# Layer 1's input projections: twelve gate tiles as six pairs in Strassen's form, the latents' tiles last

## The edit

Twelve of the sixteen gate tiles are taken in six pairs. The two tiles of a pair, the two halves of the 1024 inputs and the two halves of the 1032 columns make a 2x2 by 2x2 block product, computed with seven block products in place of eight (Strassen's form in Winograd's ordering). One block product is four input tiles by 516 columns: 4 x 3 x 2 = 24 matmuls of 258 columns. Four sums of x halves (`t`) are formed and split once; four sums of weight halves are formed per pair. The stationary part of each product is rounded on ScalarE (`p_hi`) and its low part made on GpSimd (`p_lo`), up to six products ahead. VectorE joins the products from PSUM. The order of the tiles changes as well: two gates, the rotary key's tile, the six pairs, then key latents, query latents and the last two gates. The weights of the attention's first units are split before the last tile's. `x` moves to memory of its own and is multiplied by its gains in place, on GpSimd.

```diff
+STD_TILES = (N_Z, N_Z + 1, 6, 4, 5, 0, 1, 2, 3, N_MIN - 2, N_MIN - 1)
+PAIR_BANK = (0, 2, 6, 4)
+PRODUCTS = ("p1", "p2", "p5", "p3", "p6", "p7", "p4")
...
     def gpsimd(pool):
...
+        for k in range(KT):
+            pool.wait_ge(x_lo, k + 1)
+            pool.wait_ge(x_sq, k + 1)
+            nc.gpsimd.tensor_scalar(x[:, k, :], x[:, k, :], g.gains[:, k:k + 1], 1.0, ALU.mult, ALU.mult).then_inc(x_gained, 1)
+        round_std(2)
+        rest_std(2)
+        for q in range(n_products):
+            pool.wait_ge(p_rounded, q + 1)
+            slot = q % N_PROD
+            nc.gpsimd.tensor_tensor(p_lo[slot][:], source(q), p_hi[slot][:].bitcast(F32), ALU.subtract).then_inc(p_split, 1)
+        for i in range(3, N_STD - 1):
+            round_std(i)
+            rest_std(i)
         for unit in UNITS[:N_AHEAD]:
             split_unit(nc, pool, g.hw, unit)
+        round_std(N_STD - 1)
+        rest_std(N_STD - 1)
...
     def vector(dve):
...
+        def t_add(n):
...
+            one, other = {1: (x[:, upper, late], x[:, upper, early]), 3: (x[:, lower, late], x[:, upper, late]),
+                          2: (x[:, lower, late], t_sum[1][:]), 4: (x[:, lower, early], t_sum[2][:])}[n]
+            nc.vector.tensor_tensor(t_sum[n][:], one, other, ALU.subtract).then_inc(t_summed, 1)
...
+        def join(p):
...
+            done("p2")
+            dve.wait_ge(p1_kept, p + 1)
+            stored(0)
+            add(c11, p1[:], "p2")
+            made("c11")
+            scaled(c11, early)
+            weight_sums(p + 1, (1, 2, 4))
+            done("p6")
+            stored(1)
+            add(u2[:], p1[:], "p6")
+            made("u2")
+            add(c22, u2[:], "p5")
+            made("u4")
+            add(c12, c22, "p3")
+            made("c12")
+            scaled(c12, late)
+            weight_sums(p + 1, (3,))
+            done("p7")
+            add(c22, c22, "p7")
+            made("c22")
+            scaled(c22, late)
+            add(c21, u2[:], "p7")
+            done("p4")
+            made("u3")
+            add(c21, c21, "p4")
+            made("c21")
+            scaled(c21, early)
...
+        dve.wait_ge(x_gained, KT)
+        t_add(1)
         dve.wait_ge(s_made, 3)
...
+        scale(0), scale(1)
+        weight_sums(0, (1, 2))
+        t_add(2), t_add(3), t_add(4)
+        t_low(1)
+        weight_sums(0, (4,))
+        scale(2)
+        t_low(2), t_low(3)
+        weight_sums(0, (3,))
+        t_low(4)
+        for p in range(N_PAIRS):
+            join(p)
...
+        scale(8)
+        add_z(3, 0)
+        invert(0, 6)
+        for j in range(4):
+            normal(j)
+        low(0), low(1)
+        scale(9)
+        low(2), low(3)
+        scale(10)
 
     def tensor(pe):
...
+        def product(p, i):
...
+            pe.wait_ge(p_split, q + 1)
...
+            for k in range(KH):
+                wh, wl = p_hi[i][:, k * P:(k + 1) * P], p_lo[i][:, k * P:(k + 1) * P]
+                for n, (wt, xt) in enumerate(((wh, x_hi_of), (wh, x_lo_of), (wl, x_hi_of))):
+                    for c in range(2):
+                        mm = nc.tensor.matmul(out[:, c, :], wt, xt[:, k, c * QW:(c + 1) * QW],
+                                              start=k == 0 and n == 0,
+                                              stop=k == KH - 1 and n == 2)
+            mm.then_inc(p_done, 1)
...
+        std_job(2)
+        for p in range(N_PAIRS):
+            for i in range(N_PROD):
+                product(p, i)
+        std_job(3), std_job(4), std_job(5)
+        pe.wait_ge(z_added, z_adds_of_keys)
+        square_sums(0, 4)
+        std_job(6), std_job(7), std_job(8)
+        std_job(9, range(KH))
+        pe.wait_ge(z_added, z_adds_of_queries)
+        square_sums(3, 0)
+        std_job(9, range(KH, KT))
+        std_job(10)
```

More of the change, by code:

```diff
@@ L282, in mla_in @@
     stat = sb("a_stat", [P, 2, NT + 1])
+    u2 = sb("a_u2", [P, HALF])
+    quarter = KH * HALF * 4
+    x_at = 6 * quarter
+    x = at("a_x", [P, KT, TOK], x_at)
+    t_at = {1: 0, 3: 2 * quarter, 2: 4 * quarter, 4: x_at}
+    t_hi = {n: at(f"a_t{n}_hi", [P, KH, HALF], o, R32) for n, o in t_at.items()}
+    t_lo = {n: at(f"a_t{n}_lo", [P, KH, HALF], o + quarter, R32) for n, o in t_at.items()}
+    t_sum = {n: at(f"a_t{n}_sum", [P, KH, HALF], o + quarter) for n, o in t_at.items()}
+    slot_at = [x_at + KT * TOK * 4 + 4096 * i for i in range(2)] + [root_at + 4096 * i for i in range(2)] + \
+              [x_at + 2 * quarter + 4096 * i for i in range(3)]
@@ new lines, in mla_in @@
+    p_hi = [at(f"a_p{i}_hi", [P, KH * P], o, R32) for i, o in enumerate(slot_at)]
+    p_lo = [at(f"a_p{i}_lo", [P, KH * P], o + 2048, R32) for i, o in enumerate(slot_at)]
+    p1 = at("a_p1", [P, HALF], slot_at[1] + 4096)
+    pair_raw = [at(f"a_pair_raw{u}", [P, 2, D], w_at + u * 2 * D * 4) for u in range(2)]
+    sums = at("a_sums", [P, 4, KH * P], w_at + 4 * D * 4)
+    s_buf = {1: sums[:, 2, :], 2: sums[:, 3, :], 3: sums[:, 0, :], 4: sums[:, 1, :]}
+    low_z = at("a_low_z", [P, 4, TOK], g.cq_at - g.low + 4 * TOK * 4)
@@ L283, in mla_in @@
+    low_squares = at("a_low_squares", [P, 4, TOK], g.cq_at - g.low)
+    key_z = at("a_key_z", [P, TOK], slot_at[6] + 4096)
+    key_squares = at("a_key_squares", [P, 2, TOK], room)
+    kr_part = at("a_kr_part", [ROPE, TOK], slot_at[0])[:]
+    z = [low_z[:, j, :] for j in range(4)] + [stage[:, j, :] for j in range(2)] + [key_z[:]]
+    z_squares = [low_squares[:, j, :] for j in range(4)] + [key_squares[:, j, :] for j in range(2)]
     diag = stage[:].rearrange("p v n -> p (v n)")[:, 0:(NT + 1) * P].rearrange("p (t n) -> p t n", n=P)
-    x_squares = [z[:, k, :] for k in range(N_Z)] + [root[:, 1, :]]
+    x_squares = [(stage[:, 0, :], stage[:, 1, :], root[:, 1, :])[k % 3] for k in range(KT)]
@@ L290, in mla_in @@
+    raw_in = [sem(f"a_raw_in{u}") for u in range(2)]
+    w_summed, p_rounded, p_split, p_done = sem("a_w_summed"), sem("a_p_rounded"), sem("a_p_split"), sem("a_p_done")
+    p1_kept, joined = sem("a_p1_kept"), sem("a_joined")
     job_read = sem("a_job_read")
@@ L345, in x_square, with t_high, product_high, gate @@
         def x_square(k):
+            if k >= 3:
+                act.wait_ge(x_added, max(k - 3, 1))
             nc.scalar.activation(x_squares[k], x[:, k, :], ACT.Square).then_inc(x_sq, 1)
+        def t_high(n):
+            act.wait_ge(t_summed, 4 if n == 4 else n)
+            nc.scalar.activation(t_hi[n][:], t_sum[n][:], ACT.Copy).then_inc(t_rounded, 1)
+        def product_high(q):
+            if q >= n_products:
+                return
+            p, i = q // N_PROD, q % N_PROD
+            if PRODUCTS[i] in ("p1", "p2", "p4"):
+                act.wait_ge(raw_in[p % 2], 32 * (p // 2 + 1))
+            else:
+                act.wait_ge(w_summed, 4 * p + SUM_NO[{"p5": 1, "p6": 2, "p7": 3, "p3": 4}[PRODUCTS[i]]])
+            if p:
+                act.wait_ge(p_done, q - N_PROD + 1)
+            elif i >= 4:
+                act.wait_ge(t_summed, 4)
+            nc.scalar.activation(p_hi[i][:], source(q), ACT.Copy).then_inc(p_rounded, 1)
+        def gate(h):
+            v = h % 2
+            nc.scalar.activation(stage[:, v, :], stage[:, v, :], ACT.Silu).then_inc(silu, 1)
+            act.wait_ge(silu, h + 1)
+            nc.scalar.dma_start(g.gate_dram[h], stage[:, v, 0:SEQ]).then_inc(gate_out[v], 16)
+            nc.scalar.activation(g.gate_s[:, h, :], stage[:, v, SEQ:TOK], ACT.Copy).then_inc(gate_kept, 1)
+        def std_gate(h):
+            act.wait_ge(job_read, STD_AT[N_Z + h] + 1)
+            gate(h)
+        def z_square(j):
+            act.wait_ge(job_read, STD_AT[j] + 1)
+            nc.scalar.activation(z_squares[j], z[j], ACT.Square).then_inc(z_sq, 1)
+        def roots(first, f, width):
+            for c in range(3):
+                act.wait_ge(ss_done, first + c + 1)
+                nc.scalar.activation(root[:, f, c * CH:(c + 1) * CH], ps[:, 3 + 4 * ((first + c) % 2), 0:CH],
+                                     ACT.Sqrt, scale=1.0 / width, bias=g.eps[:]).then_inc(ss_root, 1)
+        def z_high(j):
+            act.wait_ge(z_norm, LATENTS.index(j) + 1)
+            dst, src = (g.cqh[:, j, :], z[j]) if j < 4 else (g.ckvh[:, j - 4, :], z[j][:, 0:SEQ])
+            nc.scalar.activation(dst, src, ACT.Copy).then_inc(z_hi, 1)
         x_high(0)
@@ L370, in scalar @@
[L370 to L393, removed]
@@ L394, in scalar @@
-        for h in range(6, H):
-            gate(h)
+        product_high(0)
+        std_gate(0)
+        std_gate(1)
+        product_high(1), product_high(2)
+        for n in range(1, 5):
+            t_high(n)
+        product_high(3), product_high(4), product_high(5)
+        for p in range(N_PAIRS):
+            for i in range(N_PROD):
+                if i == 0:
+                    act.wait_ge(p_done, N_PROD * p + 1)
+                    if p:
+                        act.wait_ge(joined, join_no(p - 1, "u2"))
```

(151 more changed lines are left out.)

222 lines of the change are left out of this document (145 added, 77 removed).

## The computation

```python
def mla_project(h, pos, w_in, q_norm, w_qb, kv_norm):
    z = h @ w_in                                  # h: tokens x 1024, after RMSNorm
    cq = rmsnorm(z[..., :Q_LORA], q_norm)         # 512 query latents
    ckv = rmsnorm(z[..., Q_LORA:Q_LORA + KV_LORA], kv_norm)   # 256 key latents
    kpe = z[..., Q_LORA + KV_LORA:Q_LORA + KV_LORA + QK_ROPE] # 64 rotary key
    gate = z[..., Q_LORA + KV_LORA + QK_ROPE:]    # 2048 gate columns
    ...
```

## Where the time went without the edit

| | before |
|---|---|
| runs, us | 1582.8, 1582.95, 1584.95 |
| median, us | 1582.95 |
| span of the profiled execution, us | 1582.8 |
| TensorE busy | 1553.4 us (98%) |
| VectorE / ScalarE / GpSimd busy | 808.7 / 571.9 / 579.3 us |
| 0 to 37.35 us (start): TensorE busy | 32.84 us |
| 37.35 to 280.40 us (the other tiles of the input projection): TensorE / VectorE / ScalarE / GpSimd busy | 242.75 / 79.10 / 43.75 / 85.97 us |
| 280.40 us to the end: TensorE busy | 1277.80 us |
| granted TensorE clock in all three stretches | 1.00 |

### One profiled run, no edit

One profiled execution on the slowest core, in us unless ns is written; L12 is line 12 of the kernel. 1 busy time (PEld: TensorE's weight loads), 2 busy tenths in 40 slices (PEclk: granted clock), 3 DMA queues, 4 the chain that ended last, 5 costly groups with the idle time before them and its releaser, 6 DMA issues.

```text
span 1582.8 us, 27821 instructions
## 1 busy us (share of the span) xinstructions
PE 1553.4 (98%) x10652; PEld 1459.3 (92%) x10652; DVE 808.7 (51%) x1598; ACT 571.9 (36%) x1266; POOL 579.3 (37%) x661
## 2 busy tenths in 40 slices
PE   8999999999999999999999989999999999999998
PEld 8999999999999999999998668999999999977897
DVE  6136510675767767675766454003574421179415
ACT  5013211444444444444444343012232221279511
POOL 2332334134334343333333522550222323189632
PEclk9999999999999999999999999999999999999999
DMA  5112224111111111111125966669844223544233
GB/s 203 49 57 81 106 80 153 34 44 54 51 45 54 44 44 50 52 48 41 47 80 184 337 252 237 212 216 329 301 157 166 102 72 119 167 130 141 80 142 121
DMA packets 107965, 193.13 MB, mean 122 GB/s; under 512 B 10450, under 2 KB 70499, under 8 KB 107555
## 3 DMA queue, kind: packets, MB, share of 16 engines
q1 hardware_dynamic: 96260, 153.98, 29.3%
q10 hardware_dynamic: 6208, 21.26, 3.4%
q0 software_dynamic: 5376, 16.26, 2.8%
HBM read 137.36 MB, written 56.18 MB: 122 GB/s over the span
## 4 chain that ended last, share of the span: by engine, by line
PE 93%; DVE 4%; ACT 1%; issue 1%; DMA 1%; POOL 0%; SPq 0%; DVEq 0%; ACTq 0%
PE ps L129 27%; PE ps L2382 11%; PE ps L1025 9%; PE ps L1093 7%; PE ps L2622 4%; PE ps L1077 4%; PE ps L1031 3%; PE ps L1038 3%; PE ps L1060 2%; PE ps L1061 2%; PE ps L1062 2%; PE ps L1064 2%; PE ps L1063 2%; PE ps L3059 2%; PE ps L3071 2%; PE ps L2525 2%
## 5 line engine op out<-in xcount | busy, mean ns | idle before, releaser
L720 POOL TENSOR_SCALAR b_prob<-b_prob,b_share 128x896 f32<-128x896 f32 (+7 forms) x128 | 96.9, 759 | 293.0 <-DVE b_share L940 291.8
L2050 POOL CAST w_hi_d<-w_raw_d 128x1024 fp32r<-128x1024 f32 x32 | 36.0, 1125 | 272.2 <-PE ps L129 106.7
L816 ACT ACTIVATE b_pth<-ps 128x512 fp32r<-128x512 f32 (+1 forms) x160 | 86.1, 555 | 90.8 <-PE ps L1077 82.2
L808 ACT ACTIVATE b_prob<-ps,b_least 128x896 f32<-128x896 f32 (+7 forms) x128 | 94.9, 744 | 57.6 <-DVE b_least L932 57.3
L129 PE MATMUL ps<-a_xh,w_hi_a 128*128 128x344 f32 x540 | 115.0, 321 | 0.2 <-DVE a_z L438 0.2
L129 PE MATMUL ps<-a_xl,w_hi_a 128*128 128x344 f32 x540 | 114.6, 320 | 0.0
L129 PE MATMUL ps<-a_xh,w_lo_a 128*128 128x344 f32 x540 | 114.0, 319 | 0.0
L932 DVE CUSTOM_DVE_ANT_0 ps<-ps,b_mask 128x896 f32<-128x896 f32 (+7 forms) x128 | 97.4, 761 | 29.7 <-PE ps L1064 28.1
L945 DVE TENSOR_TENSOR b_ptl<-ps,b_pth 128x512 fp32r<-128x512 f32 (+1 forms) x160 | 99.2, 632 | 22.3 <-ACT b_pth L816 21.4
L1025 PE MATMUL ps<-cqh,b_w_hi 128*128 128x344 f32 x300 | 97.2, 324 | 0.3 <-DVE b_ql L870 0.3
L1025 PE MATMUL ps<-cql,b_w_hi 128*128 128x344 f32 x300 | 96.2, 321 | 0.0
(11 more groups left out here) (396 smaller groups left out, 4413.4 us busy)
## 6 DMA issues: line engine op xcount, KB each, us to landing
w_raw_d<-in_w_tiles SPq DMA_DIRECT2D x38, 512.0 KB, 4.3
c_pages<-in_cache_pages SPq DMA_DIRECT2D x80, 160.0 KB, 3.9
w_raw_a<-in_w_tiles SPq DMA_DIRECT2D x23, 512.0 KB, 3.5
gate_scratch<-a_stage ACTq DMA_DIRECT2D x16, 512.0 KB, 2.6
o_scratch<-b_ov POOLq DMA_DIRECT2D x64, 128.0 KB, 2.7
q_scratch<-f_qst ACTq DMA_DIRECT2D x16, 512.0 KB, 3.5
s_q<-q_scratch SPq DMA_DIRECT2D x32, 256.0 KB, 4.0
b_gate<-gate_scratch SPq DMA_DIRECT2D x60, 128.0 KB, 2.8
```

Of the source, the lines that this page charges most:

```text
L720: nc.gpsimd.tensor_scalar(prob[:, n % 4, 0:keys], prob[:, n % 4, 0:keys], share[:, n % 4:n % 4 + 1], 1.0, ALU.mult, ALU.mult).then_inc(nor ...
L808: nc.scalar.activation(prob_of(n, t), scores_of(n, t), ACT.Exp, bias=least[:, n % 4:n % 4 + 1], scale=-1.0, accum_out=total[:, n % 4:n % 4 ...
L816: nc.scalar.activation(pth[:, n % 4, 0:cols], ps[:, 4 + n % 2, 0:cols], ACT.Copy).then_inc(pt_hi, 1)
```

## Forecast, written ahead of the run

The prediction took TensorE to bound the stage without a break: 1583 - 16.5 (matmuls) + 2 (start) + 7 (end) = 1575.5 us. It predicted 1575 us, range 1567 to 1584.

## Measured

Change in run time: +0.22%.

| | before | after |
|---|---|---|
| median of 12 runs, us | 1583.01 | 1587.18 |
| lowest to highest, us | 1582.66 to 1584.95 | 1585.21 to 1588.10 |
| ratio after / before, 95% interval | | 1.0022 (1.0015 to 1.0030) |
| span of the profiled execution, us | 1582.8 | 1586.1 |

The kernel became slower by about 4 us (3.3 us between the two profiled executions). TensorE's work became less, as forecast, yet the time did not.

What follows compares the result with a forecast made beforehand.

Steps and rivals of the forecast that it cites:

- 16.5 (matmuls): Six pairs: 168 matmuls at 0.1185 us, 19.9 us, replace 144 costing 22.7; 2.8 us saved a pair, 16.5 in all.
- 2 (start): Kernel start: eight 2064-wide VectorE operations, about 20 us, run against one tile and the first products; 2 us charged.
- 7 (end): Stage end: query latents' chain of 22 to 26 us against about 17 us of matmuls; TensorE idles 5 to 9, charged 7.
- TensorE's 19.9 us: Each pair: VectorE's near 10 or 14 us and GpSimd's seven subtractions of about 1.4 us fit under 19.9 us of matmuls.
- unlikely case: Start costs 10 us, end 9, each pair's products wait 0.3 for joins: 1587 us; slower by over 0.2% had chance 0.11.

Runs made afterwards that it cites:

- four waits taken away: Changed kernel with gains by ScalarE, joins before weight sums in the first pair, key sums mid-tile, ninth single tile loaded before key latents' stores: 1574.48 us, ratio 0.9951.

## Review

### Why the prediction was wrong

**The main cause.** The matmuls gave back 14.8 us in the traces, but four order and contention costs took 18.7: 6.1 us at the start, 6.1 in the pairs, 5.4 around the sums of squares and 1.1 at the end of the stage. The edit that cost most by itself is the in-place multiplication of x by its gains on GpSimd: with this loop left out the kernel took 1580.4 us instead of 1587.2. With the gains on ScalarE, VectorE's joins ahead of its weight sums in the first pair, the key latents' sums half a tile later and one weight load ahead of two stores, the kernel that computes everything took 1574.5 us against 1583.0 before.

**The sum, term by term.** The prediction had 1583 - 16.5 (matmuls) + 2 (start) + 7 (end) = 1575.5 us, and nothing for waits in the pairs or for the key latents' sums. The ledger from the traces differs from it by 10.9 us: 1.7 for the rate of the matmuls, 4.1 for the start, 6.1 for the pairs, 5.4 for the sums of squares, -5.9 for the end and -0.5 for the rest of the kernel.

**The rate of the matmuls: right, a little off.** The prediction took 0.1185 us for a matmul of 258 columns from rows of 256 columns; it measured 0.1203. That makes 14.8 us and not 16.5. The page of the Trainium skill "TensorE: Matmul & The Clock Gate" (Back-to-back issue gap) states an isolated gap of N / 2.4 ns plus 2.5 ns. By it 258 columns would take 110 ns, an estimate, and the trace of this stream, with a weight load for every matmul, shows 120, so the rows of the kernel were the better guide.

**The start and what it left behind: the step that failed.** The prediction charged 2 us for "four differences of x and their lows" on VectorE, which run beside the third tile, and did not charge the eight multiplications on GpSimd at all. They begin while VectorE still makes the low parts of x that TensorE waits for, and slow it: its last addition for the norm ended 5.8 us later than before. A stretch at half clock behind this added about 1.2 us. The third tile began at 43.5 us, 6.1 us later than before. With the loop left out it began at 37.3; with the same work on ScalarE at 39.1, VectorE's operations back at 1.29 us. So most of the cost was not the added work but GpSimd and VectorE side by side: 2.08 for 1.29 us on VectorE, and 2.9 us on GpSimd for an operation that ScalarE makes in 1.14. How long GpSimd takes for it alone is not shown; its shortest was 2.1 us. The Trainium skill's "GPSIMD Engine Reference" (Specifications) says that GpSimd shares its SBUF interfaces with VectorE, with contention where a VectorE instruction has two SBUF inputs. By that rule, the traces agree in the main: `a_xl` reads x and its high part from SBUF, and weight sums, also with two SBUF inputs, took 0.68 to 1.78 us, while all 42 joins, with one input in PSUM, took 0.68 to 0.69. They do not show it for the additions of squares, which have two SBUF inputs as well: six of the seven took 1.22 us beside GpSimd, and only the last 1.89.

**The first pair: left out of the sum.** The prediction said that VectorE's and GpSimd's work in a pair fits under TensorE's 19.9 us, and charged the pairs nothing; only its unlikely case had short waits for the joins, in every pair. For five of the six pairs the claim held: they took 20.3 us each. The first took 26.0. VectorE was still busy with the differences of x and their lows until 68.2 us, then made 4.9 us of weight sums ahead of a join that TensorE needed, and TensorE stood idle 3.2 us and ran on at half clock, 1.5 us more. With the joins put first in that pair the kernel took 1583.3 us, 3.8 us less. So the start and the first pair together cost some 12 us, where the prediction had 2 for its starting work. How much of the wait was the backlog of differences, and how much the order of sums and joins behind it, was not separated: no run took the differences away.

**The end: the right chain, the wrong size.** The prediction charged 7 us for the query latents' reciprocal, normalisations and lows against 17 us of remaining matmuls. The idle end of the stage was 1.1 us: from the last sums (265.8 us) the chain took 18.3 us, not 22 to 26. The reciprocal took 6.6 us as charged, and began 1.1 us behind the sums where 2.7 us of roots had been put. The four normalisations took 4.9 us and not 6.6, and the four lows 4.7. Normalisations and lows were taken at 1.64 and up to 2.33 us from means of the kernel before. Its timeline shows what is in the lows:

```profile
156.72 4.58 DVE L477 TENSOR_TENSOR cql<-a_z,cqh 128x1032 fp32r<-128x1032 f32 x2
156.72 3.49 POOL L112 TENSOR_TENSOR w_lo_a<-w_raw_a,w_hi_a 128x1024 fp32r<-128x1024 f32 x1
172.58 2.35 DVE L477 TENSOR_TENSOR ckvl<-a_z,ckvh 128x1024 fp32r<-128x1024 f32 x2
```

Two lows of 2.3 us each ran beside a GpSimd subtraction of 3.5 us that began in the same moment, and two of 1.2 us ran with GpSimd idle. In the changed kernel GpSimd was done at 268.5 us, and the normalisations (1.29 us) and lows (1.23 us) behind it ran at full rate. So the means held the same contention that made the start slow, and here it was absent; that it would have come back beside GpSimd was not tried.

**Not in the prediction at all: the key latents' sums.** TensorE stood idle 3.1 us for a root on ScalarE, and ran the next 5.5 us at half clock. With the second set of sums this was 5.4 us more than before. Moving the sums alone gained only 0.9 us, which its spread does not tell from nothing: a weight load was stuck behind a store that waited 35.4 us for the same latents, and TensorE then waited 3.2 us for that weight tile. The two waits of 3 us, here and in the first pair, cost 5.8 and 4.7 us with the slow matmuls behind them.

The prediction's unlikely case (1587 us) met the outcome by luck: it had 10 us at the start, 9 at the end and 1.8 in the joins, and the traces have 6.1 at the start, 1.1 at the end, 6.1 in the pairs and 5.4 at the sums of squares.

### What to carry to other kernels

A form that needs fewer matmuls pays only what the new waits of TensorE leave of it. Price each place where its preparation begins or ends: here five of six pairs were as calculated, and the start, the first pair and the reordered tail took it all back. When a diff gives work to GpSimd, list what VectorE does in the same microseconds: here 8.5 us of work for ScalarE took 23.1 us on GpSimd and slowed a VectorE operation from 1.29 to 2.08 us. Before an instruction that waits is put into a queue, look at what stands behind it, and check the profile's releaser against all waits in the code.

### What the runs showed of the hardware

- Most waits of TensorE of 3.1 to 3.2 us were followed by matmuls at half clock, but not always from the first one nor for the same time. Behind the wait in the first pair the granted clock was 0.52 for 3.4 us; behind the key sums it was 0.52 for 5.5 us, and in the run with joins first 0.72 over 6 us. A wait of 1.4 us in the start of the kernel before (at 33.3 us) had a clock of 1.00 around it. In the start of the changed kernel stood two waits, of 1.4 us (until 30.6 us) and 1.5 us (until 33.7 us), and 18 matmuls of one column; behind them the clock was 0.50 for 2.7 us. In the run with the gains by ScalarE the clock stayed at 1.00 behind 3.1 us of idle time, and in the run with four waits taken away it was 0.54 behind 3.2 us in the same place. What decides between these is not shown.
- GpSimd's multiplication of 128x1032 elements took 2.1 to 3.2 us beside VectorE. Its median of 3.16 us is also the time from one `a_xl` of VectorE to the next (3.14 us, with one addition of squares between), so the two engines ran in step. Six of the seven additions, with two SBUF inputs as well, stayed at 1.22 us there, and the last, which came straight behind another addition, took 1.89; why the other operation carried most of the delay was not tried.
- ScalarE made the same multiplication in 1.14 us, and VectorE's operations beside it kept their times (`a_xl` 1.29 us, additions 1.22).
- One VectorE operation of 128x1152 elements (L726), made from two tiles that are not in PSUM, took 2.71 us beside a GpSimd subtraction in the changed kernel, and 1.36 us in the run with the gains by ScalarE, where GpSimd was idle.
- In the changed kernel the profile named GpSimd as the releaser of a wait that two other conditions stood before as well; the low that it named had been ready for 5 us, and reordering VectorE alone removed the wait.
